# Attention in a hybrid decoder step: ScalarE's copy order, and sample values with P as the weights

### What is the reference?

```python
isc = where(k_pos <= q_pos, sum_h w[t,h] * relu(iq[t,h] . ik[s]), -inf)
top_val, top_idx = top_k(isc, 256)              # kept here as a mask, 0 or -1e30
s = einsum(q, k[top_idx]) * HEAD_DIM ** -0.5    # 16 heads of 64, 4 key/value heads
p = softmax(s)
o = einsum(p, v[top_idx])
merged = sigmoid(g_att) * att + sigmoid(g_ssm) * ssd
x = x + gate1 * (merged @ w_out)
```

### What does the change do?

Two edits. In prompt attention, ACT's step n does turned(n-3) ahead of exp(n) and no longer behind it. In the samples, `values(b)` has P as weights (128 by 16) and the cached values as moving operand (256 columns): 9 products per sample in place of 18. The result stands as 16 heads by 512 in PSUM; ACT copies it to SBUF (`own_heads`, waiting for both values and for the flip before), and PE turns it by four transposes (`flip`, waiting for that copy) into the layout that `gated` reads, which now waits for `flip`. `own_heads(g-1)` stands first in ACT's iteration g; `flip(g-1)` stands behind `spread(2g+2)`, for g = 3 ahead of `turn(3)`, and the last one at the end. A wait of `turn` on `ptc` goes, and POOL's second pair of `w_out` waits for the flips.

```diff
--- before.py
+++ after.py
@@ -1347,15 +1347,15 @@
             act.wait_ge(s_q, 64)
             act.activation(q_hl[:, 0], qt[:], ACT.Copy).then_inc(AT["kh"], 1)
             for n in range(N_HEADS + 3):
+                if n >= 3:
+                    turned(act, n - 3, 1)
+                    if HEADS[n - 3][0] >= FAR_T:
+                        turned(act, n - 3, 0)
                 if n < N_HEADS:
                     w = P * (HEADS[n][0] + 1)
                     act.wait_ge(AT["nm"], n + 1)
                     act.activation(Pr[:, n % 4, 0:w], Pr[:, n % 4, 0:w], ACT.Exp, bias=nm[:, n:n + 1], scale=ATT_SCALE,
                                    accum_out=sm[:, n:n + 1]).then_inc(AT["p"], 1)
-                if n >= 3:
-                    turned(act, n - 3, 1)
-                    if HEADS[n - 3][0] >= FAR_T:
-                        turned(act, n - 3, 0)
                 if n % 2 == 0 and 2 <= n <= N_HEADS:
                     w = P * (HEADS[n - 1][0] + 1)
                     act.wait_ge(AT["r"], n)
@@ -1466,7 +1466,7 @@
         s_s0 = [sem("s_s0%d" % n) for n in range(3)]
         s_s1 = [sem("s_s1%d" % n) for n in range(3)]
         s_mh, s_ml = sem("s_mh"), sem("s_ml")
-        SA = {n: sem("smp_" + n) for n in ("s", "nm", "p", "pn", "pt", "ptc", "o", "att")}
+        SA = {n: sem("smp_" + n) for n in ("s", "nm", "p", "pn", "pt", "ptc", "o", "hc", "ft", "att")}
         SS = {n: sem("sss_" + n) for n in ("dt", "dtc", "e", "ec", "dec", "bx", "bc", "s1", "new", "y", "g", "sq", "ss", "rt", "m")}
         SP_PAGES, ACT_PAGES = range(0, 5), range(5, 8)
         assert NB == KT
@@ -1501,6 +1501,8 @@
         def rows(g):
 
             return pjf[g % 2][0:32, 0:L]
+
+        heads_out = cst[0:16, K_COS:K_COS + 512]
 
         def heads(g):
 
@@ -1542,8 +1544,6 @@
             def turn(g):
 
                 pe.wait_ge(SA["pn"], g + 1)
-                if g >= 2:
-                    pe.wait_ge(SA["ptc"], 2 * (g - 1))
                 for k in range(8):
                     pe.transpose(pj[:, g % 2, 2, 32 + k * 32:64 + k * 32], sS[:, k * P:k * P + P], ident[0:32, 0:32])
                 pe.transpose(pj[0:8, g % 2, 2, 288:320], p_own[:, 0:8], ident[0:32, 0:32]).then_inc(SA["pt"], 1)
@@ -1553,13 +1553,18 @@
                 g, o = b // 2, b % 2
                 if o == 0:
                     pe.wait_ge(SA["ptc"], 2 * g + 2)
-                for j in range(2):
-                    out = heads(g)[:, o, j]
-                    for k in range(8):
-                        pe.matmul(out, kv[b % 4][:, k, 256 + j * P:256 + j * P + P], sT[:, g % 2, k, 16 * o:16 * o + 16],
-                                  start=(k == 0), stop=False)
-                    ins = pe.matmul(out, vn[0:8, NT, j * P:j * P + P], s8[:, g % 2, 16 * o:16 * o + 16], start=False, stop=True)
-                ins.then_inc(SA["o"], 1)
+                out = pj[0:16, g % 2, 2, 256 * o:256 * o + 256]
+                for k in range(8):
+                    pe.matmul(out, sT[:, g % 2, k, 16 * o:16 * o + 16], kv[b % 4][:, k, 256:512], start=(k == 0), stop=False)
+                pe.matmul(out, s8[:, g % 2, 16 * o:16 * o + 16], vn[0:8, NT], start=False, stop=True).then_inc(SA["o"], 1)
+
+            def flip(g):
+
+                pe.wait_ge(SA["hc"], g + 1)
+                for o in range(2):
+                    for j in range(2):
+                        ins = pe.transpose(heads(g)[:, o, j], heads_out[:, 256 * o + j * P:256 * o + j * P + P], ident[0:16, 0:16])
+                ins.then_inc(SA["ft"], 1)
 
             pe.wait_ge(AT["m"], N_HEADS)
             pe.wait_ge(s_qz, 10)
@@ -1581,12 +1586,17 @@
                 if g < NB // 2 - 1:
                     keys(2 * g + 2)
                     spread(2 * g + 2)
+                    if g:
+                        flip(g - 1)
                     keys(2 * g + 3)
                     masked(g + 1)
                     spread(2 * g + 3)
+                else:
+                    flip(g - 1)
                 turn(g)
                 values(2 * g)
                 values(2 * g + 1)
+            flip(NB // 2 - 1)
             pe.wait_ge(SS["sq"], 1)
             for j in range(2):
                 for a in range(4):
@@ -1617,7 +1627,16 @@
             far_pages(act, 3, ACT_PAGES)
             act.wait_ge(AT["mul"], 4 * NT)
             act.wait_ge(s_qz, 10)
+            def own_heads(g):
+
+                act.wait_ge(SA["o"], 2 * g + 2)
+                if g:
+                    act.wait_ge(SA["ft"], g)
+                act.activation(heads_out, pj[0:16, g % 2, 2], ACT.Copy).then_inc(SA["hc"], 1)
+
             for g in range(NB // 2):
+                if g:
+                    own_heads(g - 1)
                 store_state(2 * g)
                 if g < NB // 2 - 1:
                     spread(2 * g + 2)
@@ -1639,6 +1658,7 @@
                 for b in (2 * g + 4, 2 * g + 5):
                     if b < NB:
                         far_pages(act, b, ACT_PAGES)
+            own_heads(NB // 2 - 1)
             act.wait_ge(SS["g"], 1)
             act.activation(sq8[:], g8[:], ACT.Square).then_inc(SS["sq"], 1)
             act.wait_ge(SS["ss"], 1)
@@ -1705,7 +1725,7 @@
 
             def gated(g):
 
-                dve.wait_ge(SA["o"], 2 * g + 2)
+                dve.wait_ge(SA["ft"], g + 1)
                 for j in range(2):
                     for u in range(2):
                         p, h = slice(64 * u, 64 * u + 64), 8 * j + 4 * u
@@ -1815,6 +1835,7 @@
                 if n == 0:
                     pool.wait_ge(SA["o"], NB)
                 if n == 1:
+                    pool.wait_ge(SA["ft"], NB // 2)
                     for x in range(3):
                         pool.wait_ge(s_s1[x], 16 * len(range(x, NB, 3)))
                 if n == 2:
```

### What does the profiler show before the change?

One profiled execution on the slowest core, in us unless ns is written; L12 is line 12 of the kernel. 1 busy time (PEld: TensorE's weight loads), 2 busy tenths in 40 slices (PEclk: granted clock), 3 DMA queues, 4 the chain that ended last, 5 costly groups with the idle time before them and its releaser, 6 DMA issues.

```text
span 2576.8 us, 34162 instructions
## 1 busy us (share of the span) xinstructions
PE 2281.0 (89%) x13287; PEld 2069.7 (80%) x13287; DVE 1473.3 (57%) x2413; ACT 605.2 (23%) x1005; POOL 837.1 (32%) x728
## 2 busy tenths in 40 slices
PE   7898999999999757755877879879999999999995
PEld 3893479999999756644666665679999999999995
DVE  1724345999999957766877654426432323233237
ACT  2213311010023232234655551102201000010103
POOL 0210034233333153424554331251242433424235
PEclk9997999999999978877999887669999999999997
DMA  6114322222222133225211006430210110101122
GB/s 266 62 48 141 131 82 98 90 98 82 92 88 98 49 96 80 65 57 108 50 33 25 17 1 205 164 122 33 83 66 33 48 49 33 65 33 51 47 83 82
DMA packets 110372, 203.22 MB, mean 79 GB/s; under 512 B 10405, under 2 KB 78005, under 8 KB 98741
## 3 DMA queue, kind: packets, MB, share of 16 engines
q1 hardware_dynamic: 94610, 163.90, 19.8%
q10 hardware_dynamic: 15670, 38.19, 3.9%
HBM read 161.06 MB, written 41.13 MB: 78 GB/s over the span
## 4 chain that ended last, share of the span: by engine, by line
PE 41%; DVE 5%; issue 3%; ACT 2%; DMA 2%; POOL 2%; SPq 1%; DVEq 0%; POOLq 0%; ACTq 0%
PE pj L1878 30%; PE px L1325 5%; PE pj L1559 2%; DVE Pr L1449 2%; PE pj L1314 2%; ACT PT L1378 1%; DMA raw<-in_w_out 1%; PE pj L1518 1%; PE pj L1302 1%; DMA kv_w<-in_cache_kv 1%; PE pj L1301 0%; SPq L1477 0%; POOL wlo L1835 0%; DVE M L1412 0%; ACT Pr L1353 0%
## 5 line engine op out<-in xcount | busy, mean ns | idle before, releaser
L240 PE MATMUL pj<-act_hi,whi 128*128 128x344 f32 x1344 | 430.1, 320 | 3.5 <-POOL wlo L223 2.3
L240 PE MATMUL pj<-act_hi,wlo 128*128 128x344 f32 x1344 | 429.2, 319 | 0.0
L240 PE MATMUL pj<-act_lo,whi 128*128 128x344 f32 x1344 | 428.9, 319 | 0.0
L1878 PE MATMUL pj<-ahi,whi 128*128 128x344 f32 x816 | 263.2, 323 | 12.5 <-DVE alo L2034 10.5
L215 POOL CAST whi<-raw 128x512 fp32r<-128x512 f32 (+2 forms) x100 | 66.8, 693 | 622.4 <-PE pj L240 397.3
L1878 PE MATMUL pj<-ahi,wlo 128*128 128x344 f32 x816 | 261.4, 320 | 0.0
L1878 PE MATMUL pj<-alo,whi 128*128 128x344 f32 x816 | 261.0, 320 | 0.0
L240 PEld LDWEIGHTS pj<-act_hi,whi 128*128 128x128 f32 x1344 | 252.6, 188 | 3.8 <-issue 2.6
L240 PEld LDWEIGHTS pj<-act_hi,wlo 128*128 128x128 f32 x1344 | 252.5, 188 | 0.0
L240 PEld LDWEIGHTS pj<-act_lo,whi 128*128 128x128 f32 x1344 | 252.2, 188 | 0.0
L1878 PE MATMUL pj<-u_lo,d_hi 128*128 128x344 f32 x720 | 230.6, 320 | 0.0
(11 more groups left out here) (373 smaller groups left out, 4753.1 us busy)
## 6 DMA issues: line engine op xcount, KB each, us to landing
raw<-in_w_in SPq DMA_DIRECT2D x29, 1024.0 KB, 4.9
raw<-in_w_ada SPq DMA_DIRECT2D x24, 1024.0 KB, 4.9
raw<-in_w_up SPq DMA_DIRECT2D x16, 1024.0 KB, 4.8
raw<-in_w_down SPq DMA_DIRECT2D x16, 1024.0 KB, 4.8
scr_g<-O ACTq DMA_DIRECT2D x16, 516.0 KB, 2.7
scr_c<-E ACTq DMA_DIRECT2D x16, 516.0 KB, 2.7
xb<-scr_c SPq DMA_DIRECT2D x8, 1024.0 KB, 6.7
qt<-scr_q SPq DMA_DIRECT2D x32, 256.0 KB, 5.4
```

The costliest lines, as they stand in the source:

```text
L240: ins = pe.matmul(pj[:, hs, n, 0:W3], w[:, hs, k], a[:, k, c], start=(k == 0 and m == 0), stop=(k == kt - 1 and m == 2))
L1878: ins = pe.matmul(out, a[:, k], b[:, k, c], start=(k == 0 and m == 0), stop=(k == kt - 1 and m == 2))
```

### What were the times without the change?

| | us |
|---|---|
| median of 3 runs (2577.3 to 2583.53) | 2578.71 |
| the profiled execution | 2578.58 |
| its span in the trace | 2576.8 |
| prompt attention, first to last values (L1325) | 1179.7 to 1552.0 |
| samples, end of attention to the first product of `w_out` | 1552.0 to 1708.8 |

### What happened to the run time?

Change in run time: -2.9%.

The changed kernel takes 2504.57 us (median of 4 runs, 2502.99 to 2508.58); the kernel before took 2578.01 on the same chip (2576.01 to 2583.53). The ratio is 0.9714, 95% interval 0.9695 to 0.9734: faster by 73 us. The profiled execution took 2508.58, its span is 2506.8. Forecast was 2506. The profiled execution of the changed kernel is the slowest of its four, 4 us above the median; that of the kernel before stands within 1 us of its own.

The account below looks back on a forecast made before the run. PE was taken to end the chain, through attention values, turning, ACT's copies and sample values. 2578.58 - 53 (edit 1) - 20 (edit 2) = 2505.6, forecast 2506; likeliest case 2486 to 2522, range 2486 to 2545.

Parts of the forecast that it names:

- Blocks 4 to 7: Attention: new pair periods 5.6, 6.0 and 6.9 us, block 7 1.75 less per pair plus clock; 56 us saved in all.
- the 3 us for blocks 0 to 3: Attention: odd steps' copies move ahead, scaling starts earlier; of 29.5 us waiting, nothing to 8 won, 3 taken.
- the factor of nine tenths: Attention: of the 59 us summed over blocks only nine tenths taken, 53, since pairs will not fall evenly.
- Rival 2: Attention: DVE's floor, or POOL's scaling behind it, holds blocks 5 to 7 too; 30 us come, 2529; chance 0.13.
- Rival 1: Sample values: the clock doesn't rise in the new products, edit 2 costs 2 us, 2528; chance 0.22.
- Why pairs start low: Sample values: every pair starts at a low clock behind page loads and loses 2.4 us, making 10.2 per pair.
- 4.9 us stay between the first two pairs and 7.1 between the next: Samples, g=0 to g=1 and g=1 to g=2: of 6.1 us saved, cut by loads, 4.9 stay, then 7.1.
- lie beside page waits: Samples: flips other than g=3's are covered by page waits of 1.8 to 2.7 us; uncovered, about 0.6 each.
- g = 2 to g = 3: Samples: 6.1 us saved, less 3.6 for copy, exponential and normalising that ACT's new order leaves uncovered.
- g = 3 to the sums: Samples, last pair: 6.1 us saved, own_heads(3) and flip(3) cost 1.1, sums at a better clock give 0.5.
- Rival 3: Samples: page loads take most of edit 2 as PE's waits grow; 8 us stay, 2518; chance 0.06.
- Rival 4: Attention: copy waits for unfinished transposes and holds exponential, scaling and next turning; 34 us lost, 2615; chance 0.04.

Follow-up runs that it names:

- Experiment 3: Changed kernel with VectorE's picks of the samples' largest scores cut from 1025 columns to 32; 2496.04 us, ratio 0.9681.
- second kernel of experiment 4: Changed kernel with SyncE's state loads of samples 3 to 6 ahead of the page loads of samples 4 to 7; 2495.16 us, ratio 0.9673.
- experiment 4: Two kernels, each against the changed one: flip and gate product early, 2494.9 us; only SyncE's state loads ahead of page loads, 2495.16 us.
- experiment 5: Changed kernel with, for g = 3 alone, ScalarE's exponential ahead of own_heads(2); 2502.75 us, ratio 0.9698.

### Why was the prediction right?

The time was met, and the mechanism of both edits; two sizes were off in opposite directions.

- **The copy ahead of the exponential: right.** Removed wait at L1314: 64.3 to 15.5 us (forecast under 15). PE waits 0.34 us in block 7 and not 2.05. Attention ends at 1495.1 (forecast 1499), and that with a start 7.4 us later.
- **Blocks 4 to 7: 55.3 us by their own rows, forecast 7 + 12 + 21 + 16 = 56, measured 7.1, 11.8, 21.4 and 15.0.** The pair periods came out at 5.6, 6.0, 6.8 us, and in block 7 2.1 less each, where 1.75 and the clock's 0.6 were counted. The guess that the lost cycles would go with the holes is borne out by the granted clock of 1.00.
- **The term that was mis-sized in edit 1: the 3 us for blocks 0 to 3 and the factor of nine tenths.** In blocks 0 to 3 it was 4.2 us, and the border before block 4 gave 4.8 that the forecast did not have: it began block 4 at its first values row, and ahead of that it counted the wait for ACT's scaling alone. The six us that the factor took off were not lost anywhere: pairs fell evenly. 53 should have been 64.
- **A right number with a wrong reason: block 5.** The forecast let DVE set the pace there. Experiment 3 shows PE does; DVE holds block 4 and the step before it (3.9 and 2.5 us of them). Rival 2 (DVE or POOL holds blocks 5 to 7 too, and 30 us come) is refuted: 48 us came in blocks 5 to 7 alone. POOL's wait at L1314 grew only from 43.2 to 50.6 us.
- **The values by 256 columns: right in the pair.** 9.9 to 10.6 us, forecast 10.2. Rival 1 (the clock doesn't rise) is refuted: the second sample of a pair takes 3.6 us for its 16 records, the first 5.3 to 5.95.
- **Why pairs start low: not as the prediction had it.** That idle gaps between bursts of products bring the clock down is what the Trainium skill says, TensorE: Matmul & The Clock Gate, "Why this matters for your kernels"; in front of keys(4) the trace agrees, the clock fell to 0.50 during the 5.54 us of idleness. For the pairs of values it does not carry: in the changed kernel the clock fell from 1.00 to 0.50 at 1526.5, with the first pair just begun, and PE had stood still for no more than 0.54 us at a time since 1518.17; the second kernel of experiment 4 has another such fall. And a start is not always low: that first row, with the same sample code ahead of it, took 5.31 and 6.14 us in two traces and 3.63 in the five others with the new values. The 2.4 us per start came from a row and held; the reason beside them is not borne out.
- **The step that failed: 4.9 us stay between the first two pairs and 7.1 between the next.** 0.9 and 2.5 stayed by the two traces compared here, 3.0 and 2.0 by the means of the four traces with the old samples (38.0 and 38.1 us) and of four with this order on DVE (35.0 and 36.1). keys(5) started 23.9 us after the values against 28.4, 4.6 us better, near the 4.9 counted, and with 0.72 us of waiting. The working gave less than it counted, though: 1589.2 and 16 us are 1605.2 and not 1606.7, and the first buffer came free only 2.3 us earlier (its pages were asked for 6.6 us after the start of the values, 8.9 before). keys(7) came 4.0 us earlier where 7.1 were counted, as the wait for pages in front of keys(6) grew. The larger part is the sentence that the other flips "lie beside page waits". The flips do; but `gated`, which moved behind the flip in DVE's wait, and through it `masked`, were not followed. DVE's list has `state(2g+1)` and `normal(g)` ahead of `gated(g-1)`. The old `gated` had the same place in the list, but the keys came late enough to cover it. Faster keys ran into the next engine's order. Experiment 4 shows the cause from both ends.
- **g = 2 to g = 3: forecast 2.5, measured 0.4.** The uncovered path was seen and priced at 3.6 us, 4.7 by experiment 5; the missing piece is L1724 beside GpSimd.
- **g = 3 to the sums: forecast 5.0, measured 4.8.** The flip and the copy cost the 1.1 us as worked out. From the sums to `w_out` 3.4 us came where 0.5 was counted: the sums took 1.90 us and not 3.53 at a better clock. The other 1.8 is DVE's merge behind them, five lines of small operations that took 6.96 us and not 8.74. Nothing in them was changed; they met GpSimd's rows at other moments (last section). The forecast had no term for it.
- Edit 2 in sum: 0.9 + 2.5 + 0.4 + 4.8 + 3.4 + 0.2 (from the end of attention to the first values) = 12.2, forecast 20; from the last attention values to the sums 134.0 us, where about 122 stood as the sign. Rival 3 (8 stay, since the keys wait for pages) is half right: the keys' waits for pages did grow, 10.2 to 12.4 us, past the ten that were named as a sign of being wrong. But they are not what held the gain, as with the same loads and `gated` early the stage is another 13 us shorter.
- Rival 4 (ACT held by transposes that aren't done) did not set the pace: ACT's waits for them grew from 6.4 to 38.7 us, 1.35 at a time in block 7, and the blocks got shorter all the same.

Left open are the 7.4 us ahead of attention. The first L1325 lies at 1182 to 1188 in all nine experiments and at 1179.7 only in the trace of the kernel before; the code there is the same in all. One place is seen in the windows of the kernel before and of the changed one, 0.05 of the clock over 100 us, so about 5 us:

```profile
300.00:400.00 100.00, 95.84 (x509) 71.49 (x508) 44.14 (x41) 19.48 (x23) 28.55 (x24) 1.00 0.26 95
```

```profile
300.00:400.00 100.00, 95.39 (x471) 67.23 (x471) 37.29 (x37) 21.19 (x25) 24.33 (x23) 0.95 0.25 88
```

The same window is at 0.95 in six of the nine experiments, which begin attention at 1184 to 1188, at 0.97 in two (1183.6 and 1183.7) and at 0.98 in the one that begins it at 1182.2. As kernels with the same code up to there differ by 5 us among themselves, I take it for scatter between executions; that is argued and not shown. The medians' gain of 73.4 us lies between the 77.4 of the changed stages and the rest and the span's 70.0. The total was met by luck in this sense: edit 1 gave 11 us more than forecast and edit 2 gave 8 less.

### What carries over to other kernels?

- When an engine stands still for data whose work was ready on another engine, look at that engine's list: a swap of two instructions was worth 64 us here. Some 18 of them, by an estimate, were no wait at all but cycles that the clock had lost around the holes (in the windows of the kernel before 0.26 x 13 at the border, 0.11 x 76 in block 6, 0.10 x 67 in block 7); PE's waits, 48 us less, leave 16.
- Shortening a stage moves the wait to whatever stood covered behind it. Follow every reader of what the edit produces (flip, then `gated`, then `masked`), on each engine's list, not only the transfers.
- Two engines that are equally full in a window don't say which is the bound; take work off one of them and see whether the period moves.
- Compare a stage among several kernels that share its code before reading a few us from one trace of it: here the attention repeats to 0.1 us, the samples to 4 to 7.

### What did the runs show of the hardware that was not expected?

Small operations of DVE between SBUF tiles take many times their length when they begin while GpSimd is at work. L1724, 32 by 8 elements, stands 44 times in the eleven traces. 24 times no row of GpSimd was running, and it took 0.22 us; 20 times one was, and it took 1.75 to 2.32 us and ended 0.01 to 0.03 us behind that row, as in 1613.60 + 2.31 = 1615.91 against 1613.55 + 2.34 = 1615.89. (The numbers of lines are the changed kernel's; the other kernels have the same operations.) L1723, 32 by 1025, takes 0.74 us alone; in the 21 cases where a row of GpSimd was running it ended 0.54 or 0.55 us behind that row and took up to 2.78 us. Who comes first matters: L1723 kept its 0.74 us in nine rows in which GpSimd began 0.2 to 0.74 us after it; one row with a lead of 0.05 us took 2.50. DVE's L1732, which reads PSUM, took 0.74 us in both cases (in the kernel before, at 1610.41, with a row of GpSimd from 1610.52 on). The merge in front of `w_out` pays for the same thing, before (two rows) and after (one):

```profile
1702.85 2.34 POOL L1829 TENSOR_TENSOR early<-raw,early 128x1024 fp32r<-128x1024 f32 x1
1702.88 2.39 DVE L1733 TENSOR_TENSOR sm_g<-sm_g,sg 128x64 f32<-128x64 f32 x1
```

```profile
1635.20 0.94 DVE L1753 TENSOR_TENSOR sm_g<-sm_g,sg 128x64 f32<-128x64 f32 x1
```

That fits the Trainium skill, SBUF — State Buffer, "SBUF: two separate sides", by which GpSimd and a DVE operation that has two SBUF inputs or runs in a two-port mode hold a common pair of ports for a whole instruction, whichever starts first. The merge has two SBUF inputs; whether L1723 and L1724 run in such a mode no run here shows. The trace agrees in the ends of the rows, though GpSimd's spans are rough.

Products with 16 columns of weights and 256 moving columns reach the 2.4 GHz level: 16 records in 3.63 us at a granted clock of 1.00, as the attention's products with 128 columns of weights (3.62). The old products of the same values, 128 columns of weights and 16 moving, stood at 0.50 for 16.1 us in each of the four pairs.
